# Routing a mixture-of-experts layer in three rounds in place of four, with two weight loads moved behind the first gathers

## The edit

Blocks 1 to 8 are routed in the rounds 1-3, 4-6 and 7-8; before, they were routed in the rounds 1-2, 3-5, 6-7 and 8. Block 0 keeps its own round. The slots of blocks 0 to 6 are written in other iterations; those of blocks 7 and 8 are written one after the other behind the mixer, where only block 8 was. Two units, which were asked for right behind the last slot writes (7 and 8 in layer 0, 6 and 7 in layer 1), are now asked for behind the gathers of the first two experts, ahead of the three that already stood there.

```diff
--- before.py
+++ after.py
@@ -36,9 +36,9 @@
 BLOCKS = [(0, 1)] + [(1 + 2 * b, 2) for b in range(8)]
 NBLK = len(BLOCKS)
 LAST = NBLK - 1
-GROUPS = ((0,), (1, 2), (3, 4, 5), (6, 7), (8,))
-
-SLOTTED = {3: (0,), 5: (1, 2), 8: (3, 4), 9: (5,), 10: (6, 7)}
+GROUPS = ((0,), (1, 2, 3), (4, 5, 6), (7, 8))
+
+SLOTTED = {3: (0,), 6: (1, 2), 7: (3,), 9: (4, 5), 10: (6,)}
 
 CONVERTED = (4, 4, 4, 5, 4, 4, 4, 4)
 NX = 10
@@ -1804,9 +1804,8 @@
                         for u in ((5, 6), (4, 5))[l]:
                             load_unit(l, u)
                 assert staged == len(staged_units)
+                slot_scatter(l, LAST - 1)
                 slot_scatter(l, LAST)
-                for u in ((7, 8), (6, 7))[l]:
-                    load_unit(l, u)
 
             def gather(l, e):
                 for j in range(NJ):
@@ -1840,7 +1839,7 @@
                 pool.wait_ge(*at("tcol_", l))
                 gather(l, 0)
                 gather(l, 1)
-                for u in ((9, 10, 11), (8, 9, 11))[l]:
+                for u in ((7, 8, 9, 10, 11), (6, 7, 8, 9, 11))[l]:
                     load_unit(l, u)
                 for e in range(NE):
                     if e + 2 < NE:
```

## The program it belongs to

```python
def grouped_moe(x, w_router, router_bias, w_gate, w_up, w_down):
    t = x.reshape(B * S, D)
    logits = t.astype(jnp.float32) @ w_router.astype(jnp.float32)  # (T, E)
    scores = jax.nn.softmax(logits, axis=-1)
    sel = (scores + router_bias.astype(jnp.float32)).reshape(T, N_EXPERT_GROUPS, EXPERTS_PER_GROUP)
    group_score = lax.top_k(sel, TOP_K)[0].sum(-1)  # (T, G)
    group = jnp.argmax(group_score, axis=-1)  # (T,)
    in_group = jnp.take_along_axis(sel, group[:, None, None], axis=1)[:, 0]
    _, local = lax.top_k(in_group, TOP_K)  # (T, K)
...
    h = jax.nn.silu(jnp.einsum('td,edf->tef', t, w_gate)) * jnp.einsum('td,edf->tef', t, w_up)
    h = h * combine[:, :, None]  # only the selected experts carry non-zero weight
    out = jnp.einsum('tef,efd->td', h, w_down)

def reference(x, ...):
    for l in range(DEPTH):
        mix = hybrid_mixer(x, ...)
        x = layer_norm(DEEPNORM_ALPHA * x + mix, ln1_g[l], ln1_b[l])
        ffn = grouped_moe(x, ...)
        x = layer_norm(DEEPNORM_ALPHA * x + ffn, ln2_g[l], ln2_b[l])
```

## Where the time went without the edit

| | before |
|---|---|
| time, median of 3 runs | 1808.25 us (1807.72 to 1841.66) |
| profiled execution | 1802.06 us; span of its slowest core 1800.4 us |
| busy share of the span | PE 74%, VectorE 46%, GpSimd 39%, ScalarE 32% |
| granted TensorE clock | 0.833 on the slowest core |
| chain that ended last | PE 34%, DMA 26%, VectorE 15%; gathers alone (`arena<-x1b,tcol`) 15% |
| end of layer 0's mixer to its experts | last logits at 515.4, list read 543.5 to 550.5, first gather issued at 552.2, first expert matmuls near 561 us |
| the same in layer 1 | last logits at 1382.2, list read 1410.5 to 1418.2, first gather issued at 1419.9 us |
| DMA share, 580:700 us | 0.98 to 1.02; PE busy 11.0 of 20 us in 620:640 |
| DMA share, 750:800 us | 0.69; PE busy 47.0 of 50 us |

### Its profile

The page is one execution under the profiler, slowest core; times in us unless marked ns, Lnnn a source line. Parts: engine busy times, 40 slices in busy tenths (PEclk is TensorE's granted clock), DMA queues, the critical chain, the costliest instruction groups (busy, mean ns, idle before and its releaser), DMA issues.

```text
span 1800.4 us, 29426 instructions; the slowest of 8 cores (1754.6 to 1800.4 us)
## 1 busy us (share of the span) xinstructions
PE 1331.0 (74%) x9500; PEld 959.1 (53%) x9500; DVE 819.9 (46%) x1971; ACT 583.4 (32%) x916; POOL 709.7 (39%) x793
## 2 busy tenths in 40 slices
PE   2699999888825778797627897998894376789920
PEld 2577777666524445455326675776663244556610
DVE  2546574345552222243535655565645222333337
ACT  1444443333311222132114443345331122223325
POOL 1463425333434333344215443454452333345423
PEclk9798999888857978798859997899885588899965
DMA  9999999999758999789566999999997799899674
GB/s 184 144 135 135 136 136 121 134 152 143 126 93 161 262 280 264 193 155 217 102 194 82 117 135 140 140 125 151 153 152 145 122 245 282 229 275 227 115 229 202
DMA packets 72631, 302.97 MB, mean 168 GB/s; under 512 B 17815, under 2 KB 19343, under 8 KB 50176
## 3 DMA queue, kind: packets, MB, share of 16 engines
q0 software_dynamic: 39168, 164.11, 63.8%
q1 hardware_dynamic: 33024, 136.32, 25.6%
q10 hardware_dynamic: 256, 0.20, 0.0%
HBM read 353.72 MB, written 154.04 MB: 282 GB/s over the span
## 4 chain that ended last, share of the span: by engine, by line
PE 34%; DMA 26%; DVE 15%; issue 10%; POOL 5%; another core or an unknown queue 4%; ACT 3%; SPq 1%; DVEq 1%; POOLq 0%; ACTq 0%
DMA arena<-x1b,tcol 15%; PE ps L758 5%; PE ps L540 4%; PE ps L713 4%; PE ps L716 4%; DVE arena L1057 4%; PE ps L611 3%; DMA x1b<-arena 3%; DMA x1d<-arena 3%; PE ps L587 2%; DVE rsc L1060 2%; DMA arena<-x1d 2%; PE ps L490 2%; PE ps L492 2%
## 5 line engine op out<-in xcount | busy, mean ns | idle before, releaser
L1830 POOL DMA_INDIRECT x1d<-arena,tcol x96 | 153.2, 1596 | 366.2 <-ACT arena L1001 243.7
L540 PE MATMUL ps<-arena 128*128 128x256 bf16 (+1 forms) x2108 | 237.3, 274 | 0.2 <-issue 0.2
L540 PEld LDWEIGHTS ps<-arena 128*128 128x128 bf16 x2108 | 202.8, 99 | 28.6 <-issue 0.3
L713 PE MATMUL ps<-arena 128*128 128x384 bf16 (+1 forms) x1024 | 168.0, 309 | 21.5 <-DVE arena L1060 12.4
L1587 POOL TENSOR_TENSOR lnr<-lnmv,mhalf 128x1 f32<-128x1 f32 x66 | 82.4, 1248 | 239.7 <-DVE lnmv L1053 209.7
L716 PE MATMUL ps<-arena 128*128 128x384 bf16 (+1 forms) x1024 | 166.6, 307 | 9.3 <-issue 9.3
L1060 DVE TENSOR_TENSOR arena<-arena,ps 128x384 bf16<-128x384 f32 x128 | 70.6, 554 | 218.3 <-PE ps L716 218.3
L990 ACT ACTIVATE arena<-ps 128x384 f32<-128x384 f32 x128 | 62.7, 490 | 236.0 <-PE ps L713 236.0
L713 PEld LDWEIGHTS ps<-arena 128*128 128x128 bf16 x1024 | 101.7, 101 | 69.5 <-issue 28.1
L587 PE MATMUL ps<-arena 128*128 128x512 bf16 x528 | 127.4, 398 | 14.3 <-DVE arena L1057 14.3
L758 PE MATMUL ps<-arena 128*128 128x512 bf16 x512 | 135.9, 426 | 2.2 <-DVE arena L1060 2.2
(11 more groups left out here) (185 smaller groups left out, 2196.4 us busy)
## 6 DMA issues: line engine op xcount, KB each, us to landing
arena<-wst SPq DMA_DIRECT2D x66, 1024.0 KB, 24.2
wst<-w_gate POOLq DMA_DIRECT2D x22, 1024.0 KB, 50.1
wst<-w_up POOLq DMA_DIRECT2D x22, 1024.0 KB, 53.8
wst<-w_down POOLq DMA_DIRECT2D x22, 1024.0 KB, 51.9
x1d<-arena SPq DMA_DIRECT2D x33, 512.0 KB, 32.0
arena<-x1d SPq DMA_DIRECT2D x33, 512.0 KB, 10.7
arena<-w_gate POOLq DMA_DIRECT2D x10, 1024.0 KB, 20.0
arena<-w_up POOLq DMA_DIRECT2D x10, 1024.0 KB, 23.8
```

Source lines behind the costliest of these rows:

```text
L540: ins = pe.matmul(ps[:, bank, q * 256:q * 256 + n], M.Dk[cc][:, k, :], M.hb[b % 2][:, cc, k:k + n], start=k == 0, stop=k == CW - 1)
L713: ins = pe.matmul(ps[:, pg, 0:n], Wg[:, k, fc * 128:(fc + 1) * 128], xg[:, k, 0:n], start=k == 0, stop=k == 7)
L1830: pool.indirect_dma_start(out=x1d, out_offset=bass.IndirectOffsetOnAxis(ap=tcol[:, q:q + 1], axis=0), in_=yo_b[n % NYO], in_offset=None, b ...
```

## Forecast, written ahead of the run

The expert stage's first part was taken as bound by DMA, behind each mixer's serial end. Net +6 us, +7 with the end, per layer, about half taken (+3 to +4), in both layers: 1814 us, range 1797 to 1828.

## Measured

The kernel now needs 0.73% more time.

| | before | after |
|---|---|---|
| time, median of 15 runs each, taken in turn | 1813.91 us | 1826.68 us |
| ratio, 95% interval | | 1.0073 (1.005 to 1.0095) |
| profiled execution, slowest core | core 1, span 1800.4 us | core 4, span 1831.3 us |
| cores of the profiled execution | 1754.6 to 1800.4 us | 1774.1 to 1831.3 us |

What follows compares the result with a forecast made beforehand.

Steps and rivals of the forecast that it cites:

- The serial end of the mixer: Layer 0, last logits to slot writes: -5.2 us without the round, +1.1 larger last round, +5.0 four more writes; sum +0.9 us.
- the six-tile round in block 8's iteration: Middle rounds of the mixer: their number stays, a six-tile round moves into block 8's iteration, estimated 0 to +2 us per layer.
- The list: Before the experts: slot writes' landing (6.50 us), list read (7.00) and first gather lose their competition; an estimated 5 us comes back.
- The bytes: Expert stage, behind the first gathers: two unit loads, about 2 MB, add some 11 us of transfers where DMA is full.
- some is absorbed where the engines are not full, so I take about half: Expert stage: of +7 us per layer about half is taken, +3 to +4, the same in layer 1.

## Review

### Why the prediction was right, and the one step that was too kind

**Main cause.** The change is 0.7% slower (1.0073, 1.005 to 1.0095) because in each layer it takes two 1 MB weight loads out of a stretch where DMA idles and puts them into one where DMA is full and TensorE waits for gathered tokens. Moved alone, with the old routing rounds, these loads made the kernel slower by 0.94% (0.59 to 1.28); with the loads left out altogether the changed kernel was 0.43% faster than before (0.12 to 0.73); with the loads kept in place and only repeated in the full stretch it was slower by 1.09% (0.66 to 1.52).

**The serial end of the mixer, forecast +0.9 us per layer: right.** The prediction said that without the round of blocks 6 and 7 the last logits start 5.2 us earlier, that a last round of four tiles gives 1.1 us back, and that four more slot writes give back 5.0. In the mean of eight cores the last logits started 4.3 and 4.7 us earlier, counted from the last LayerNorm, and the last slot write was 1.8 and 1.0 us later. Rounds and slot writes changed alone gave 1.002 (0.9986 to 1.0054): a whole round per layer was removed, a chain some 13 us long, and VectorE worked 12.6 us less in the two layers together, and nothing came of it. Only 4 to 5 us of that round had held up the last logits; the rest of it had run beside other work, and those 4 to 5 us went into the four-tile round and the slot writes in a row, at 1.24 to 1.28 us each. The 0 to 2 us that the prediction gave to the six-tile round in block 8's iteration stay open: layer 0's last LayerNorm ended at 493.2 us before and at 495.0 after, but also at 495.0 with only the loads moved and at 491.0 with only the rounds changed.

**The list, forecast to gain 5 us per layer from less competition: right in size, if a little low.** The first gather was issued 5.9 and 6.1 us earlier, counted from the last LayerNorm, with the slot writes' end later by 1 to 2 us included, so 7.7 and 7.1 us counted from the last slot write; with the loads moved alone it was 5.0 and 6.5 us earlier. The 48 KB read of the list fell from 8.1 us to 2.7 us (mean of eight cores and two layers); with the rounds changed and the loads left in place it took 9.5 us. One part was not as told: from the issue of the last slot write to the start of the list read, 6.4 us before, it took 5.9 us when only the loads were moved and 6.0 us when only the rounds and writes were changed; only with both it fell, to 4.4 us (2.6 to 5.9 on the cores). Why is not settled.

**The bytes, forecast as 11 us per layer: right.** The estimate was the share of DMA time that the two loads filled before (0.90 of 12 us). Measured by the last expert's scatter-add after the first gather, the lag was 11 and 15 us in the changed kernel, 10 and 12 with the loads moved alone, 13 and 13 with the loads repeated: 12 us in the mean. Leaving the loads out of the changed kernel took the time from 1.0073 to 0.9957, 21 us or 10.5 per layer. Repeating them in the kernel before, which adds the bytes and gives no earlier list, made the mean span of the cores 22.7 us longer, 11.3 per layer.

**The step that failed: "some is absorbed where the engines are not full, so I take about half".** The terms alone said 11 - 5 + 0.9, about +7 us per layer or +14 in all; the measured +0.73% is 13 us. Halving them gave +6 us in all. Nothing was absorbed below the 11 us of the bytes: their lag was 17 to 19 us at expert 1, 12 us at expert 6, and 10 to 15 us at expert 15 (the changed kernel, the loads moved alone and the loads repeated). The reason given for the half was that DMA is only 0.69 busy later in the expert stage. But there TensorE is busy 47 of 50 us (750 to 800 us of the kernel before): when DMA is no longer the limit, TensorE nearly is, and it has little slack to catch up what it lost while it waited. That this is why nothing was paid back is read from that row; no run changed the slack. The range, 1797 to 1828 us, held the measured 1826.68 us, but only just; the forecast of 1814 us was counted from 1808.25 us, and the kernel before was measured in more runs at 1813.91 us, so that 5.7 us of the distance are not the change's.

By the mean of the cores the account looks different in one term. There the list and the rounds gave back 15.4 us (the changed kernel with the loads left out; by the slowest core 0.43%, 8 us), 7.7 per layer where the sum had about 4, and the changed kernel's mean span was only some 7 us longer (1800.4 us against 1793.1, taken at another time). That this is close to the forecast +6 is luck: two errors, the half and a gain put too low, cancel there. Why the slowest core loses more than the mean is not shown.

**How the loss looks, and what it is not.** It first looks like order in a queue: the changed kernel issues five loads and then expert 2's gathers, the last of which landed 41.71 us after its issue, and expert 1's results came 17 us later, since TensorE transposes expert 2's tokens before it ends expert 1. With expert 2's gathers issued ahead of the loads, expert 1's results were back at 40 us after the first gather; but then the gathers of expert 3 came late, TensorE waited 15.95 us there, and the time was 1.0098 (1.0054 to 1.0142), no better. The Trainium skill, page "DMA: Bandwidth & Descriptors", section "Issuing engines are not separate DMA queues", says that DMAs of all issuing engines run on the same 16 DMA engines and interleave. The trace agrees: the DMA share between 560 and 620 us was 0.98 to 1.02 whichever stood first, the loads or expert 2's gathers, and the queues of both engines had parts of it. In 560:580 of core 4 of the changed kernel GpSimd's queue (q0) filled 95%, in 580:600 SyncE's (q1), with its converted units, filled 30% (packets, MB, share of 16 engines):

```profile
q0 software_dynamic: 441, 3.22, 95.2%
q1 hardware_dynamic: 402, 0.19, 5.6%
...
q0 software_dynamic: 597, 2.34, 68.2%
q1 hardware_dynamic: 601, 1.50, 30.1%
```

Reordering a full resource moves the wait; it doesn't shorten it.

The first lag (17 to 18 us) is larger than the 11 us of transfers and shrinks to some 12 us later. That fits a queue that gets only part of the engines while another stream runs beside it, and has the difference back when the other has less to do; this was only argued. The Trainium skill, page "DMA: Bandwidth & Descriptors", section "Queues, rings and completion order", says that each DMA engine goes round-robin between the queue rows that have work; no run here isolates that.

### What to carry to other kernels

Before moving a transfer, look at the DMA share where it is and where it goes: in an idle stretch it costs the latency of small transfers beside it (here 5 to 7 us per layer), in a full one its whole engine time (here 11 us). Don't discount such a cost by later slack of the same resource if the engine that waited is the limit there. And a serial chain on one engine is worth only the part that another engine's chain doesn't cover: a round of 13 us removed per layer brought the last logits 4.5 us forward, and the larger last round and the writes that were gathered behind it took those.

### What the runs showed of the hardware

- A small DRAM read beside large loads is slow: the 48 KB list read took 8.1 us (6.4 to 11.6 on the cores) beside two 1 MB loads, and 2.4 us (1.6 to 3.3) when nothing but these loads had been moved away.
- Unit loads that convert from float32 on the way fill the DMA engines at a lower rate than copies: 153 GB/s at a share of 0.83, and 171 GB/s at 1.01, where mostly converting loads ran (counted by the bf16 side); 266 to 277 GB/s at 1.00 to 1.02 between 600 and 640 us, where gathers, scatter-adds and copies of converted units did. So 2 MB of them weigh like some 3 MB of the others, an estimate from these rates. How much of it is the conversion and how much the size of the packets is not separated here.
- The cores don't pay alike: leaving the loads out shortened the mean span of the cores by 15.4 us, the slowest core's by 0.43%, or 8 us. A sum made per core is better checked by the mean over the cores than by the time of the slowest.
